# Feed-forward loop steps of a two-block transformer kernel: the down projection and the turns of its inputs on 64-row parts of the TensorE array

### What does this kernel compute?

```python
def swiglu(h, wg, wu, wd):
    return (jax.nn.silu(h @ wg) * (h @ wu)) @ wd

    for i in range(DEPTH):            # DEPTH = 2
        a = nsa_mixer(x, ...) if i % 2 == 0 else moba_mixer(x, ...)
        x = layer_norm(ALPHA * x + a, ln1_g[i], ln1_b[i])
        f = swiglu(x, ffn_wg[i], ffn_wu[i], ffn_wd[i])
        x = layer_norm(ALPHA * x + f, ln2_g[i], ln2_b[i])
```

### What was edited?

In steps 2 to 9 of each feed-forward part, each down-projection matmul over 128 array rows becomes two over 64 rows: rows 0 to 63 and rows 64 to 127 hold their halves of the same stationary block. The two parts of a pair work on different halves of the sequence, and so on different banks: a first pass lets part 0 add to half 0 and part 1 to half 1, and a second pass crosses them. TensorE waits with a semaphore of its own (`crossed`) until the first pass is through with the banks that the second enters. The turns become eight 64 x 64 blocks of the identity instead of four of 128 x 128, in banks 2 and 3 instead of bank 2, with the patterns that read them changed to match. A step then has 48 down matmuls and 8 transposes instead of 24 and 4, and the multiplied numbers are the same. TensorE's hardware loop over these steps is written out; ScalarE's and VectorE's are kept. Gate and up, and chunks 0, 1 and 10, stay as they were, but the turns of chunk 1 are by parts too.

```diff
-        hT_ps = ps[:, 2, :].rearrange("p (h t r) -> p h t r", h=HALF, t=2)
+        first_hT_ps = ps[:, 2, :].rearrange("p (h t r) -> p h t r", h=HALF, t=2)
+        hT_ps = ps[:, 2:4, 0:256].rearrange("p q (n r) -> p n q r", r=HD)
+        def by_parts(of):
+            return of[:, :, :, :].rearrange("p h t (q r) -> p (h t) q r", r=HD)
...
                 def turn_hidden(c):
                     pe.wait_ge(h_ready, c0 + c + 1)
                     for half in range(HALF):
                         for t in range(2):
-                            last = nc.tensor.transpose(hT_ps[:, half, t, :], h_rows[:, half, P * t:P * (t + 1)], ident[:, :])
+                            for part in range(2):
+                                on = slice(HD * part, HD * (part + 1))
+                                last = nc.tensor.transpose(hT_ps[:, 2 * half + t, part, :],
+                                                           h_rows[on, half, P * t:P * (t + 1)], ident[on, on])
                     last.then_inc(hT_done, 1)
...
-                def step(c, at, later):
-
-                    chunk(at - 1, (0, 1), count=later + (at - 1))
+                def crossed_down(s, half_of, c):
+                    for k in range(2):
+                        at = slice(1024 * k + 512 * c, 1024 * k + 512 * (c + 1))
+                        for rows_of, weights_of in ((h_hi, w_hi), (h_hi, w_lo), (h_lo, w_hi)):
+                            for part in range(2):
+                                on, half = slice(HD * part, HD * (part + 1)), half_of ^ part
+                                last = nc.tensor.matmul(ps[:, 4 + 2 * half + c, :], rows_of[on, half, k, :],
+                                                        weights_of[on, s, at], start=False, stop=False)
+                    return last
+
+                def step(c, at):
+                    s_down, crossings = (at + 1) % SLOTS, 2 * (c0 // NFC * (NFC - 3) + c - 2)
+                    chunk(at - 1, (0, 1))
                     pe.wait_ge(h_lo_ready, c0 + c)
-                    pe.wait_ge(lo_ready, later + (at + 2))
-                    down((at + 1) % SLOTS, False)
+                    pe.wait_ge(lo_ready, at + 2)
+                    crossed_down(s_down, 0, 0).then_inc(crossed, 1)
+                    crossed_down(s_down, 0, 1).then_inc(crossed, 1)
+                    pe.wait_ge(crossed, crossings + 1)
+                    crossed_down(s_down, 1, 0)
+                    pe.wait_ge(crossed, crossings + 2)
+                    crossed_down(s_down, 1, 1).then_inc(w_used, 1)
                     turn_hidden(c)
...
-                with pe.Fori(0, (NFC - 3) // AT_ONCE) as t:
-                    for j in range(AT_ONCE):
-                        step(AT_ONCE * t + (2 + j), u0 + 3 * (2 + j), TURN_UNITS * t)
+                for c in range(2, NFC - 1):
+                    step(c, u0 + 3 * c)
```

More of the change, by code:

```diff
@@ L229, in build @@
         xT_done = sem("xT_done")
+        crossed = sem("crossed")
         v_step = sem("v_step")
@@ L657, in hidden_hi @@
                     act.wait_ge(hT_done, c0 + c + 1)
-                    copy(h_hi[:, :, :, :], hT_ps).then_inc(h_hi_ready, 1)
+                    if isinstance(c, int) and c == 0:
+                        copy(h_hi[:, :, :, :], first_hT_ps).then_inc(h_hi_ready, 1)
+                    else:
+                        copy(by_parts(h_hi), hT_ps).then_inc(h_hi_ready, 1)
                 act.wait_ge(first_sums, u0 // U_FF1 + 1)
@@ L1063, in hidden_lo @@
                     dve.wait_ge(h_hi_ready, c0 + c + 1)
-                    minus(h_lo[:, :, :, :], hT_ps, h_hi[:, :, :, :].bitcast(f32)).then_inc(h_lo_ready, 1)
+                    if isinstance(c, int) and c == 0:
+                        minus(h_lo[:, :, :, :], first_hT_ps, h_hi[:, :, :, :].bitcast(f32)).then_inc(h_lo_ready, 1)
+                    else:
+                        minus(by_parts(h_lo), hT_ps, by_parts(h_hi).bitcast(f32)).then_inc(h_lo_ready, 1)
                 def last_lo_half(half):
@@ L1451, in down, with turn_first_hidden @@
                     last.then_inc(w_used, 1)
+                def turn_first_hidden():
+                    pe.wait_ge(h_ready, c0 + 1)
+                    for half in range(HALF):
+                        for t in range(2):
+                            last = nc.tensor.transpose(first_hT_ps[:, half, t, :], h_rows[:, half, P * t:P * (t + 1)], ident[:, :])
+                    last.then_inc(hT_done, 1)
                 def turn_hidden(c):
@@ L1476, in ffn @@
                 rows_by_weights(u0 + 2, 0, 1, CHUNK_BANKS[1][1]).then_inc(w_used, 1)
-                turn_hidden(0)
+                turn_first_hidden()
                 pe.wait_ge(lo_ready, u0 + 4)
```

### Where does the old version spend its time?

How to read it: one execution, slowest core, us unless ns; L and a number is a source line. 1 busy time by engine, 2 the same in 40 slices (tenths; PEclk the granted TensorE clock), 3 DMA queues, 4 the chain that set the end, 5 groups by cost and what they waited for, 6 DMA issues and landing times.

```text
span 642.2 us, 8849 instructions
## 1 busy us (share of the span) xinstructions
PE 629.8 (98%) x3435; PEld 507.2 (79%) x3435; DVE 399.1 (62%) x512; ACT 310.6 (48%) x442; POOL 22.8 (4%) x68
## 2 busy tenths in 40 slices
PE   9999999999999999999999999999999999999995
PEld 7877766688888888888878888768888888888884
DVE  5885788867754444545588655777674454554436
ACT  6572599834544443333444455774454333344420
POOL 4000000001000000000000000000100000000002
PEclk9999999999999999999999999999999999999998
DMA  8983520136575554545534653322576444555301
GB/s 305 420 346 134 169 95 2 32 107 250 203 262 197 196 188 175 180 181 192 196 132 139 254 197 131 132 89 110 197 272 243 178 177 180 194 196 196 132 0 65
DMA packets 18863, 113.05 MB, mean 176 GB/s; under 512 B 2832, under 2 KB 3344, under 8 KB 6288
## 3 DMA queue, kind: packets, MB, share of 16 engines
q1 hardware_dynamic: 16672, 102.65, 44.0%
q10 hardware_dynamic: 1008, 5.77, 2.2%
q0 software_dynamic: 1152, 4.19, 2.1%
HBM read 111.56 MB, written 1.05 MB: 175 GB/s over the span
## 4 chain that ended last, share of the span: by engine, by line
PE 91%; DVE 5%; ACT 2%; issue 1%; DVEq 0%; ACTq 0%
PE ps L1133 26%; PE ps L1135 26%; PE ps L1134 26%; PE ps L1225 2%; PE ps L1357 2%; ACT arena L603 2%; DVE arena L948 1%; PE ps L1457 1%; DVE neg_max L932 1%; PE ps L1215 1%; PE ps L1297 1%; PE ps L1168 1%; PE ps L1391 1%; PE ps L1221 1%; PE ps L1176 1%
## 5 line engine op out<-in xcount | busy, mean ns | idle before, releaser
L757 DVE TENSOR_TENSOR w_lo<-raw,w_hi 128x2048 fp32r<-128x2048 f32 (+2 forms) x102 | 220.4, 2167 | 102.5 <-ACT w_hi L471 101.8
L471 ACT ACTIVATE w_hi<-raw 128x2048 fp32r<-128x2048 f32 (+2 forms) x102 | 184.9, 1818 | 101.0 <-PE ps L1135 90.7
L1133 PE MATMUL ps<-w_hi,a_hi 128*128 128x512 f32 x564 | 223.8, 397 | 0.6 <-DVE a_lo L757 0.6
L1135 PE MATMUL ps<-w_hi,a_lo 128*128 128x512 f32 x564 | 220.0, 390 | 0.0
L1134 PE MATMUL ps<-w_lo,a_hi 128*128 128x512 f32 x564 | 219.7, 389 | 0.0
L1133 PEld LDWEIGHTS ps<-w_hi,a_hi 128*128 128x128 f32 x564 | 105.9, 188 | 23.8 <-issue 1.7
L1135 PEld LDWEIGHTS ps<-w_hi,a_lo 128*128 128x128 f32 x564 | 105.8, 188 | 22.7
L1134 PEld LDWEIGHTS ps<-w_lo,a_hi 128*128 128x128 f32 x564 | 106.0, 188 | 20.8
L1133 PE MATMUL ps<-w_hi,h_hi 128*128 128x512 f32 x160 | 62.6, 391 | 0.0
L1135 PE MATMUL ps<-w_hi,h_lo 128*128 128x512 f32 x160 | 62.3, 390 | 0.0
L1134 PE MATMUL ps<-w_lo,h_hi 128*128 128x512 f32 x160 | 62.3, 389 | 0.0
(11 more groups left out here) (173 smaller groups left out, 515.7 us busy)
## 6 DMA issues: line engine op xcount, KB each, us to landing
raw<-stream SPq DMA_DIRECT2D x93, 1024.0 KB, 4.8
arena<-w ACTq DMA_DIRECT2D x4, 1024.0 KB, 14.2
rows<-norms POOLq DMA_DIRECT2D x8, 512.0 KB, 4.8
raw<-stream SPq DMA_DIRECT2D x4, 512.0 KB, 8.2
x_cols_raw<-x_cols SPq DMA_DIRECT2D x4, 256.0 KB, 6.3
x<-x_rows ACTq DMA_DIRECT2D x1, 1024.0 KB, 5.4
out<-x SPq DMA_DIRECT2D x3, 256.0 KB, 2.0
raw<-stream ACTq DMA_DIRECT2D x2, 256.0 KB, 4.8
```

What stands on the lines that cost most here:

```text
L471: return nc.scalar.activation(dst, src, ACT.Copy, scale=scale)
L757: return nc.vector.tensor_tensor(dst, a, b, ALU.subtract)
L1133: nc.tensor.matmul(dst, hi, m_hi, start=start, stop=False)
L1135: return nc.tensor.matmul(dst, lo, m_hi, start=False, stop=stop)
```

### How long did it take before?

| what | value |
|---|---|
| time, median of 3 runs | 643.86 us (643.85 to 644.12) |
| span of the profiled execution | 642.2 us |
| mean granted TensorE clock | 0.997 of full speed |
| PE busy | 629.8 us, 98% |
| weight loads (PEld) busy | 507.2 us, 79% |
| DVE busy | 399.1 us, 62% |
| ACT busy | 310.6 us, 48% |
| chain that ended last | PE 91%, DVE 5%, ACT 2%, issue 1% |

### Faster or slower?

Slower: a run takes 0.63% more time than it did.

The changed kernel takes 647.99 us (median) against 643.99 for the kernel before: slower, ratio 1.0063 (95% interval 1.0050 to 1.0075), 4.0 us. The profiled execution spans 646.4 us against 642.2, with the granted clock at 0.996 against 0.997, the full 2.4 GHz in both.

What follows compares the result with a forecast made beforehand. TensorE, never idle in a loop step, was taken to set the pace: pairs 5.12, entry 0.21, turns 0.28 and leaving 0.20 make 5.81 us against 5.89, 1.3 us less over sixteen steps. Forecast 642.8 us, range 640.0 to 648.5.

Steps and rivals of the forecast that it cites:

- pairs of parts without the gap: Down projection of a step: two 64-row parts overlap and pairs follow every 213 ns, 24 x 213 ns = 5.12 us.
- entry: Switch from whole array into parts, ahead of the down matmuls: 0.21 us a step, taken from the attention scores.
- turns: Eight turns of 64 columns behind the down matmuls: about 0.28 us a step, where four transposes took 0.44.
- leaving: Switch back to the whole array: the first whole-array matmul behind the parts takes 0.43 instead of 0.23, costing 0.20 us.
- two parts work at once: Two 64-row parts overlap: eight attention-score records took 0.85 us, against 1.28 one after the other.
- parts that do not overlap: Counter-case in the down projection: float32r parts not overlapping at all would add 80 us; the scores speak against it.
- The strongest way to the other side: Float32r down parts keep the 14 ns gap: 6.08 us a step, 3 us more in all, 647 us.

### Why was the prediction wrong?

**The main cause of the outcome.** The array changes its form twice in each of sixteen steps, from whole to 64-row parts in front of the down projection and back behind the turns. The change cost 4.0 us (647.99 against 643.99), and this shows why: with the same part matmuls spread over two stays in parts a step instead of one (a stay lasts from the switch into parts to the switch back), the kernel took 656.1 us, 8.0 us more, or 0.50 us per additional stay; with only half of the down projection by parts but still one stay, it took 648.05 us, the full loss; and with gate and up by parts as well, so that nothing is switched for eight steps, it took 642.7 us against 643.97 for the kernel before. In the trace an entry costs about 0.24 us (the down projection takes 5.69 us instead of 5.45) and an exit 0.20 (the first whole-array matmul behind takes 0.43 instead of 0.23 to 0.24). Against these 0.44 us stand 0.20 us for the smaller turns. That leaves 0.24 us a step, 3.8 us in sixteen steps. (This is how the chain of waits divides it. By the starts of the matmuls, turns and exit are both about 0.15 us, and again cancel.)

The Trainium skill, in TensorEngine Tiling (Array Packing), Key Properties, says that changing the tiling mode drains the engine, while changing between tiles of one mode does not. The trace agrees on the first: the last start before and the first behind the entry lie 0.32 us apart instead of 0.23. The first matmul then holds the next back by another 0.10 us. Its weights are the reason as far as the trace shows it. In a steady stream a matmul's weight load (PEld) starts 0.22 us ahead of it, as at 204.16 for the matmul of 204.38; at the switch the load starts only with its own matmul, at 204.70:

```profile
204.16 0.19 PEld L1149 LDWEIGHTS ps<-w_hi,a_lo 128*128 128x128 f32 x1
204.70 0.19 PEld L1497 LDWEIGHTS ps<-w_hi,h_hi 64*128 64x128 f32 x2 [0.35 <-issue]
```

Behind the whole turns of the kernel before, where nothing is switched, the load is late as well (210.08 for the matmul of 210.11), and the next matmul is held back by the same 0.09 us. No run changed the load alone, so this part is an inference.

**The step that failed: "pairs of parts without the gap".** I forecast 24 x 213 = 5.12 us for the down projection, 0.33 us below the 5.45 before. With 0.16 us expected from the smaller turns, this term was to outweigh the 0.41 us of the two switches and leave a gain of 0.08 us a step, about 642.6 us. It is wrong by all of its 0.33 us: pairs of parts start 227 ns apart, as whole matmuls do. I had derived it from the attention scores, which also run on 64-row parts. Their eight records took 0.85 us where 0.64 was the least possible, and I gave all the excess to the entry and none to gaps. For the scores that was right: two of their pairs start at 78.77 and 78.99 us, which is their stream of 213 ns. But those are float32 matmuls in two passes, at two cycles a column, and the down matmuls are float32r at one. A number from one data type was carried to another. The same trace had the warning: on the whole array the float32 turns start about 108 ns apart at a stream of 107 (209.76, 209.86, 209.97 and 210.08 us), while float32r matmuls of 256 columns (the gates, at 29.7 to 31.4 us) start some 118 ns apart at the same stream. As far as these rows go, the gap belongs to the type and not to the form of the array.

**What the gap is.** It is a nearly fixed price per float32r matmul, or per weight load, since each matmul here has its own: with each 512-column down matmul cut into two of 256, starts were 120 ns apart (13 ns over the stream, against 14 for 512 columns) and the kernel took 648.8 us, 4.7 more. It does not come from two parts getting in each other's way: with the second part's down matmuls left out the kernel stayed at 648.1 us. What in the engine takes these 12 to 14 ns stays open.

**The other terms held.** Forecast and measured in the chain of waits: entry 0.21 and 0.24 us, turns 0.28 and 0.24, leaving 0.20 and 0.20. The forecast that two parts work at once held too, and so the case of parts that do not overlap, 80 us more, did not come. The strongest way to the other side that I named was that float32r parts keep the gap of 14 ns, so that "the two switches per step are paid for nothing", at 647 us. This is what happened; I had given a loss of over 0.2% a chance of 0.33 and a gain of that size 0.40. Its sum was 1 us low mainly because I put the entry at 0.15 us there, taking part of it for gaps.

**Not the cause.** The written-out loop: alone it took 643.98 us against 643.97. The other engines: their busy times are those of before (VectorE 399.1 us, ScalarE 310.6 us), and TensorE has no new idle time. The waits on its own semaphore between the passes: the pairs on both sides of them keep their 0.23 us, and the turns alone by parts, which need no such wait, cost 2.6 us as well.

**How the two halves add up.** With the turns alone by parts the kernel took 646.55 us, with the down projection alone by parts 650.1, each against 643.97. The losses are 2.6 and 6.1 us, 8.7 together, and each half pays its own stay; made at once they share it, and cost 4.0. Neither half is the guilty one.

### What carries over to other kernels?

Price a change of the array's tiling by the number of switches, not by the matmuls in it: here 0.50 us for going in and out once between 512-column float32r matmuls, as much as two such matmuls on the whole array, and 0.38 where the exit was in front of whole turns (6.1 us over sixteen steps), so a stay has to save more than that, or be merged with its neighbours until the stays are few. Splitting these full-height products into two 64-row parts gained nothing by itself; it paid only where it avoided a switch beside work that does gain, as the turns here. And take the distance between two starts from rows of the same data type and form as the planned work.

### What did the runs show that was not expected?

Two 64-row parts do not always start their matmuls in program order. In the run with part 0 alone in the down projection, turns that must be those of part 1, and which stand behind all 24 down matmuls in the program, start beside the last of them, each just behind the start of a matmul of part 0:

```profile
209.39 0.39 PE L1497 MATMUL ps<-w_hi,h_hi 64*128 64x512 f32 x1
209.40 0.27 PE L1481 MATMUL ps<-ident,arena 64*128 64x64 f32 x1
209.62 0.39 PE L1497 MATMUL ps<-w_lo,h_hi 64*128 64x512 f32 x1
209.63 0.27 PE L1481 MATMUL ps<-ident,arena 64*128 64x64 f32 x1
209.85 0.39 PE L1497 MATMUL ps<-w_hi,h_lo 64*128 64x512 f32 x1
```

The turn at 209.40 us is 0.45 us ahead of the last matmul that precedes it. The Trainium skill, in TensorE: Matmul & The Clock Gate, The mechanism (of packing small matmuls), says that matmuls start and end strictly in program order, so that one semaphore increment on the last of several parts covers them all. This run shows otherwise for starts, when one part has less queued than the other; with both parts loaded alike, as in the changed kernel, the two of a pair share one start to 0.01 us. It does not speak against the advice on the increment: the last turn to end does so at 210.48 us, and ScalarE, which waits for the increment on the last turn of the program, starts at 210.53.

The price of a switch depends on its neighbours. In the chain of waits, leaving the parts costs 0.15 us in front of whole turns (the four take 0.59 instead of 0.44) and 0.20 in front of matmuls of 512 columns. A stay around the eight small turns alone was the cheapest: 2.6 us over sixteen steps, with the 0.14 us a step that these turns save added back, make an estimated 0.30 us for going in and out, against 0.50 between matmuls of 512 columns.
